# Prompt attention of a hybrid decoder step: ScalarE and VectorE copy the transposed probabilities first in a step

## The chip, the cores and the metric

The kernel runs on one core of a Trainium2 chip. The core's engines work side by side, each through its own list of instructions in the order of the program, and wait for one another by semaphores: TensorE (PE in the profile, PEld for its weight loads), VectorE (DVE), ScalarE (ACT), GpSimd (POOL) and SyncE (SP), which issues transfers. The metric is the device time of one execution in microseconds (us); the smaller the better.

## What is computed

The reference is one layer of a decoder: a projection, a gated linear recurrence, sparse attention in three branches, a merge and a feed-forward block, for a prompt of 512 tokens and for 8 samples with caches. The change lies in the attention of the prompt alone. With 512 keys and a window of 512, the prompt's selected and window branches are causal softmax attention over all blocks of 128 keys up to the token's own:

```
def masked_softmax(s, mask):
    s = jnp.where(mask, s.astype(jnp.float32), NEG)
    e = jnp.where(mask, jnp.exp(s - jnp.max(s, axis=-1, keepdims=True)), 0.0)
    return e / jnp.maximum(jnp.sum(e, axis=-1, keepdims=True), 1e-30)
...
def gqa_attend(q, k, v, mask):
    s = jnp.einsum('bntgrd,bnsgd->bngrts', q, k) * ATT_SCALE
    p = masked_softmax(s, mask)
    return jnp.einsum('bngrts,bnsgd->bntgrd', p.astype(v.dtype), v), p
```

The results of the three branches are weighted by gates and summed; the weights of the gates are multiplied into the probabilities here.

## The kernel before

The kernel is one hand-ordered program: each engine has a list of its own, and semaphores written out by hand tie the lists together. The prompt's attention is a loop of 64 steps (NU). A step is one tile of 128 queries (i), one pair of key groups (gp), one head of each (r) and one branch (br); the two heads of a step are its halves, e = 0 and e = 1. STEPS goes through the tiles in two rounds: first tiles 3 and 0 in turn, then tiles 2 and 1, two steps of one tile and then two of the other:

```
TILES = ((3, 0), (2, 1))
STEPS = [(i, gp, r, br) for ij in TILES for gp in range(2) for r in range(R) for i in ij for br in range(2)]
```

So the widths of the keys (128 times i + 1) go 512, 512, 128, 128 over and over in the first 32 steps, and 384, 384, 256, 256 in the last 32. Four steps are called a period here, a step of 512 or 384 a wide one, and the steps of a period have places 0 to 3.

What happens to step n:
- PE writes the masked scores of both halves into two banks of PSUM, which alternate from step to step (`masked_scores`, L2084 for the mask and L2086).
- DVE takes the maximum of both halves in one instruction (L1495), and signals it by `nm_ok`.
- ACT takes the exponentials of the two halves, with their sums (L1022), and signals `p_ok`.
- DVE takes the reciprocal of the sums (L1500, signal `cf_ok`) and multiplies half 0 by it and by the gate (L1503, signal `pn_ok[0]`); POOL does the same to half 1 (L784, signal `pn_ok[1]`).
- PE transposes half 0 into bank 4 and half 1 into bank 5, 128 keys at a time (L2119, signal `t_ok` after each half). There is one bank for each half, so a half is overwritten only after the copy of the step before (`pT_ok`).
- ACT copies half 0 out of bank 4 (L1032, `pT_ok[0]`), DVE half 1 out of bank 5 (L1509, `pT_ok[1]`).
- PE multiplies the values (`values`, L2073, and L2067 for the compressed branch in every second step, signal `pv_ok`), and after every second step DVE copies the result out (`heads_out`, L1481 and L1482, signal `on_ok`).

The engines work on different steps at a time. With TLAG = 2 and VLAG = 3, round n of PE's list is: scores of step n, transposing of step n - 2, values of step n - 3. Round n of ACT's list is: exponentials of n, copy of n - 2. Round n of DVE's list is: results of n - 4 (when n is odd), maximum of n, reciprocal and weighting of n - 1, copy of n - 2. POOL goes step by step after `cf_ok`. Every 16 steps (NQ) the compressed scores of the next quarter are worked in between: `c_scores` and `c_probs` on DVE, L2047 and `c_transposes` on PE, `c_exp` and `c_evac` on ACT. Four times DVE also copies queries of the samples (`sample_queries`). After the loop PE goes on with the attention of the samples.

Of the kernel before, what the change touches and what calls it, by code (L numbers as in the profile page):

```python
# [17 lines left out]
ACT = mybir.ActivationFunctionType  # L18
AX = mybir.AxisListType

P = 128
# [63 lines left out]
def wait(eng, semaphore, value):  # L85

    if value > 0:
        eng.wait_ge(semaphore, value)


def build(nc, x_p, x_s, cache_c, cache_s, ptab, win_kv, st_hg, st_cv, w_in, lb_lg, hg_g, w_out, w_up,
# [3 lines left out]
    with ctx:  # L95
# [437 lines left out]
        def sbanks(n):  # L533

            return 2 * ((n + 1) % 2)
# [317 lines left out]
        def _(act):  # L853
# [160 lines left out]
                if u == U_NQ + 5:  # L1014
                    c_exp(0)
            for n in range(NU + TLAG):
                if n < NU:
                    w = (STEPS[n][0] + 1) * P
                    act.wait_ge(nm_ok, n + 1)
                    wait(act, t_ok, 2 * (n - 2))  # L1020
                    for e in range(2):
                        ins = a.activation(pr[n % 3][e][:, 0:w], ps[:, sbanks(n) + e, 0:w], ACT.Exp, bias=nmx[:, n % 4, e:e + 1],  # L1022
                                           accum_out=ssm[:, n % 4, e:e + 1])
                    ins.then_inc(p_ok, 1)
                m = n - TLAG
                if m >= 0:
                    i = STEPS[m][0]
                    if m % NQ == 0:
                        c_evac(m // NQ)
                    act.wait_ge(t_ok, 2 * m + 1)  # L1030
                    wait(act, pv_ok, m - 1)
                    a.activation(pT[m % 2][0][:, 0:i + 1, :], ps[:, 4, 0:(i + 1) * P].rearrange("p (j t) -> p j t", t=P),  # L1032
                                 ACT.Copy).then_inc(pT_ok[0], 1)
                if n % NQ == NQ - 3 and n < NU - 3:
                    c_exp(n // NQ + 1)

# [168 lines left out]
        def _(dve):  # L1205
# [281 lines left out]
            for n in range(NU + VLAG + 1):  # L1487
                m = n - VLAG - 1
                if m >= 0 and m % 2:
                    heads_out(m)  # L1490
                if n < NU:
                    w = (STEPS[n][0] + 1) * P
                    dve.wait_ge(sc_ok, n + 1)
                    wait(dve, p_ok, n - 3)
                    v.tensor_reduce(nmx[:, n % 4, :], ps[:, sbanks(n):sbanks(n) + 2, 0:w], AX.X, ALU.max, negate=True).then_inc(nm_ok, 1)  # L1495
                m = n - 1
                if 0 <= m < NU:
                    i, gp, r, br = STEPS[m]
                    dve.wait_ge(p_ok, m + 1)
                    v.reciprocal(ssm[:, m % 4, :], ssm[:, m % 4, :]).then_inc(cf_ok, 1)  # L1500
                    dve.wait_ge(cf_ok, m + 1)
                    w = pr[m % 3][0][:, 0:(i + 1) * P]
                    v.tensor_scalar(w, w, ssm[:, m % 4, 0:1], gv[:, i, 8 * gp + r, 1 + br:2 + br], ALU.mult, ALU.mult).then_inc(pn_ok[0], 1)  # L1503
                m = n - TLAG
                if 0 <= m < NU:
                    i = STEPS[m][0]
                    dve.wait_ge(t_ok, 2 * m + 2)
                    wait(dve, pv_ok, m - 1)
                    v.tensor_copy(pT[m % 2][1][:, 0:i + 1, :], ps[:, 5, 0:(i + 1) * P].rearrange("p (j t) -> p j t", t=P)).then_inc(pT_ok[1], 1)  # L1509
                if n % NQ == NQ - 4 and n < NU - 4:  # L1510
                    c_scores(n // NQ + 1)
                if n % NQ == NQ - 2 and n < NU - 2:
                    c_probs(n // NQ + 1)
                if n in (6, 10, 22, 26):
                    sample_queries(n // NQ, int(n % NQ == 10))
# [918 lines left out]
```

## Time and profile before

| | us |
|---|---|
| median of 3 runs | 1722.35 |
| the runs | 1716.12 to 1727.54 |
| the profiled execution | 1722.62 |
| its span, first to last instruction | 1720.9 |
| PE busy | 1646.8 (96% of the span) |
| DVE busy | 907.5 (53%) |
| ACT busy | 540.4 (31%) |
| POOL busy | 571.4 (33%) |

The loop of 64 steps takes the stretch from about 557 to 748 us of the span. A busy PE is not PE at its peak, since matmuls overlap in its pipeline; what a matmul group takes is best read from the start of one group to the start of the next. Line numbers (L1509) are those of the kernel before; the change moves some of them.

### The profile page before, as it was taken

Reading aid. Unit: us, or ns where it says so; the run is one execution under the profiler, and the core shown is the slowest. Engines: PE = TensorE matmul, PEld = TensorE weight load, DVE = VectorE, ACT = ScalarE, POOL = GpSimd, SP = SyncE. Lnnn points to the kernel's source line nnn. Section 1 sums busy time; section 2 is a strip of 40 time slices with the busy share of each in tenths; the row PEclk is TensorE's granted clock in tenths of the full one; section 3 lists DMA queues with packets and bytes.
Section 4 is the critical chain, followed back from the end, with each engine's and each line's share of the span. In section 5 each row is a group of like instructions: output and inputs, shape, how many; then the busy total and the mean of one; then the engine's idle time right before and its main releaser. Section 6 shows DMA issues by size and latency. Waiting matters only on the chain.

```text
span 1720.9 us, 25318 instructions
## 1 busy us (share of the span) xinstructions
PE 1646.8 (96%) x9368; PEld 1137.5 (66%) x9368; DVE 907.5 (53%) x1672; ACT 540.4 (31%) x1309; POOL 571.4 (33%) x630
## 2 busy tenths in 40 slices
PE   7999999999999889988999999999799999999998
PEld 5677777777877555556777777764677777753333
DVE  6788788861001777764555542333577777740002
ACT  3223233322111445545666641112222222220101
POOL 2333323221000234257776521400455565520000
PEclk9999999998999999999999999999899999999999
DMA  8787787846260000048999963420422233221211
GB/s 268 261 271 248 264 271 269 289 167 215 70 157 3 11 17 23 2 118 272 298 286 293 285 215 98 132 86 19 122 74 74 75 83 85 65 74 41 82 46 55
DMA packets 201013, 248.78 MB, mean 145 GB/s; under 512 B 32201, under 2 KB 173850, under 8 KB 192538
## 3 DMA queue, kind: packets, MB, share of 16 engines
q1 hardware_dynamic: 178556, 137.70, 27.3%
q0 software_dynamic: 21248, 109.46, 18.6%
q8 instruction: 76, 1.25, 0.3%
q14 instruction: 45, 0.37, 0.1%
q10 hardware_dynamic: 1088, 0.00, 0.0%
HBM read 236.09 MB, written 19.29 MB: 148 GB/s over the span
## 4 chain that ended last, share of the span: by engine, by line
PE 85%; DVE 7%; DMA 3%; issue 2%; ACT 1%; POOL 0%; SPq 0%; ACTq 0%; DVEq 0%; POOLq 0%
PE ps L2272 23%; PE ps L1815 10%; PE ps L2401 9%; PE ps L1826 5%; PE ps L2177 4%; PE ps L2226 4%; PE ps L2190 4%; PE ps L2027 4%; PE ps L2339 4%; DMA mem<-in_cache_cmp_kv,pidx 3%; PE ps L2119 2%; DVE mem L1302 2%; PE ps L2073 2%; PE ps L2086 2%; PE ps L2234 2%
## 5 line engine op out<-in xcount | busy, mean ns | idle before, releaser
L2272 PE MATMUL ps<-mem 128*128 128x288 f32 x1296 | 324.7, 408 | 3.0 <-DMA mem<-in_w_up 3.0
L2272 PEld LDWEIGHTS ps<-mem 128*128 128x128 f32 x1296 | 245.5, 191 | 69.9 <-DMA mem<-in_w_up 3.1
L1815 PE MATMUL ps<-mem 128*128 128x288 f32 x1024 | 257.9, 410 | 1.0 <-DVE mem L1237 1.0
L1815 PEld LDWEIGHTS ps<-mem 128*128 128x128 f32 x1024 | 192.0, 190 | 56.8 <-issue 4.6
L775 POOL DMA_INDIRECT mem<-in_cache_sel_kv,sidx x192 | 182.5, 951 | 68.4 <-issue 52.2
L1302 DVE TENSOR_TENSOR mem<-mem 128x2048 f32<-128x2048 f32 x56 | 147.8, 2640 | 51.1 <-DMA mem<-in_cache_cmp_kv,pidx 51.0
L2401 PE MATMUL ps<-mem 128*128 128x512 f32 x352 | 162.0, 604 | 0.0
L729 POOL DMA_INDIRECT mem<-in_cache_cmp_kv,pidx x56 | 56.0, 999 | 226.4 <-DVE mem L1302 175.7
L2401 PEld LDWEIGHTS ps<-mem 128*128 128x128 f32 x352 | 63.5, 189 | 80.1 <-issue 80.0
L784 POOL TENSOR_SCALAR mem<-mem,ssm,gate 128x512 f32<-128x512 f32 (+3 forms) x43 | 33.5, 780 | 235.4 <-DVE ssm L1500 235.4
L1601 DVE TENSOR_TENSOR mem<-ps,mem 128x512 f32<-128x512 f32 x64 | 44.2, 691 | 99.6 <-PE ps L2190 82.8
L1749 DVE SCALAR_TENSOR_TENSOR mem<-mem,cpar 128x592 f32<-128x592 f32 x88 | 93.3, 1081 | 1.6
L2226 PEld LDWEIGHTS ps<-ident,mem 128*128 128x128 f32 x576 | 62.4, 141 | 36.6 <-issue 35.8
L1826 PE MATMUL ps<-mem 128*128 128x256 f32 x384 | 85.9, 385 | 0.0
L1022 ACT ACTIVATE mem<-ps,nmx 128x128 f32<-128x128 f32 (+3 forms) x107 | 55.7, 526 | 90.5 <-DVE nmx L1495 90.4
L2177 PE MATMUL ps<-mem 128*64 128x128 f32 (+1 forms) x1216 | 84.0, 279 | 0.0
L1826 PEld LDWEIGHTS ps<-mem 128*128 128x128 f32 x384 | 73.5, 193 | 11.6 <-issue 1.5
L2226 PE MATMUL ps<-ident,mem 128*128 128x128 f32 x576 | 78.7, 280 | 2.0 <-issue 2.0
L1495 DVE TENSOR_REDUCE nmx<-ps 128x2 f32<-128x1024 f32 (+3 forms) x64 | 52.7, 824 | 40.9 <-PE ps L2086 39.6
L842 POOL COPY mem<-mem 128x2 f32<-128x2 f32 x44 | 32.1, 729 | 126.1 <-issue 102.7
L2177 PEld LDWEIGHTS ps<-mem 128*64 128x64 f32 (+1 forms) x1216 | 64.7, 136 | 13.1 <-issue 12.3
L1075 ACT ACTIVATE mem<-ps 128x512 f32<-128x512 f32 x96 | 52.1, 594 | 51.7 <-PE ps L2226 44.9
(391 smaller groups left out, 2620.3 us busy)
## 6 DMA issues: line engine op xcount, KB each, us to landing
mem<-in_cache_sel_kv SPq DMA_DIRECT2D x320, 128.0 KB
mem<-in_w_up SPq DMA_DIRECT2D x44, 512.0 KB, 5.2
mem<-in_w_in SPq DMA_DIRECT2D x32, 512.0 KB, 5.9
mem<-in_w_in SPq DMA_DIRECT2D x14, 1024.0 KB, 10.0
mem<-in_w_down SPq DMA_DIRECT2D x10, 1024.0 KB, 5.1
mem<-in_state_win_kv SPq DMA_DIRECT2D x16, 512.0 KB
out<-in_state_win_kv POOLq DMA_DIRECT2D x8, 1008.0 KB, 15.3
mem<-in_x_prompt SPq DMA_DIRECT2D x8, 512.0 KB, 5.5
```

What stands on the lines that cost most here:

```text
L775: pool.indirect_dma_start(kring[kq % NKR][:, j, :], None, pool_rows, bass.IndirectOffsetOnAxis(sidx[:, i:i + 1], 0)).then_inc(pg_g[kq % NK ...
L1302: ins = v.tensor_tensor(acc, acc, crot[u % 2], ALU.add)
L1749: ins = v.scalar_tensor_tensor(o, e, cpar[:, q, k:k + 1], o, ALU.mult, ALU.add)
L1815: mm = t.matmul(ps[:, 2 * (u % 2) + a, 0:NHF], lhs(k), hT[:, k, a * NHF:(a + 1) * NHF], start=(k == 0), stop=(k == KD - 1))
L1826: mm = t.matmul(ps[0:n, 2 * (u % 2) + a, 0:WB], hT[:, k, i * P:i * P + n], w[:, k, :], start=(k == 0), stop=(k == KD - 1))
L2027: mm = t.matmul(ps[:, 2 * (u % 2) + a, 0:NHF], lhs(k), hT[:, k, a * NHF:(a + 1) * NHF], start=(k == 0), stop=(k == KD - 1))
L2177: mm = t.matmul(out[gp * S:(gp + 1) * S, br * P:(br + 1) * P], pTs[m % 2][0:rows_in, j, gp * S:(gp + 1) * S], values, start=False, stop=(c ...
L2190: mm = t.matmul(out, qbd[:, b, gp, :], kTs[kq % 3][gp], start=True, stop=True)
L2226: mm = t.transpose(ps[:, bank, j * P:(j + 1) * P], kring[kq % NKR][:, j, gp * P:(gp + 1) * P], ident[:, :])
L2272: mm = t.matmul(ps[:, bank, 0:NHF], lhs[:, k, :], rhs[:, k, :], start=(first and k == 0), stop=(k == KD // 2 - 1), skip_group_check=True)
L2339: mm = t.matmul(out, ohg[:, k, i * P:i * P + n], ws[:, k % 2, a * 512:(a + 1) * 512], start=(k == 0), stop=(k == order[-1]))
L2401: mm = t.matmul(ps[:, bank, :], gT[:, k, i * P:i * P + n], ws[:, k - k0, :], start=(k == 0), stop=(k == NF - 1))
```

## The change

Two pieces of code trade places inside their loops, with their waits. On ACT the copy of step n - 2 (and `c_evac`, which stands ahead of it in every sixteenth round) now comes ahead of the exponentials of step n. On DVE the copy of step n - 2 now comes after `heads_out` and ahead of the maximum of step n; it stood behind the weighting of step n - 1. Nothing is added or removed, no instruction has another size, and the lists of PE, POOL and SP are the same.

```
--- before.py
+++ after.py
@@ -1014,14 +1014,6 @@
                 if u == U_NQ + 5:
                     c_exp(0)
             for n in range(NU + TLAG):
-                if n < NU:
-                    w = (STEPS[n][0] + 1) * P
-                    act.wait_ge(nm_ok, n + 1)
-                    wait(act, t_ok, 2 * (n - 2))
-                    for e in range(2):
-                        ins = a.activation(pr[n % 3][e][:, 0:w], ps[:, sbanks(n) + e, 0:w], ACT.Exp, bias=nmx[:, n % 4, e:e + 1],
-                                           accum_out=ssm[:, n % 4, e:e + 1])
-                    ins.then_inc(p_ok, 1)
                 m = n - TLAG
                 if m >= 0:
                     i = STEPS[m][0]
@@ -1031,6 +1023,14 @@
                     wait(act, pv_ok, m - 1)
                     a.activation(pT[m % 2][0][:, 0:i + 1, :], ps[:, 4, 0:(i + 1) * P].rearrange("p (j t) -> p j t", t=P),
                                  ACT.Copy).then_inc(pT_ok[0], 1)
+                if n < NU:
+                    w = (STEPS[n][0] + 1) * P
+                    act.wait_ge(nm_ok, n + 1)
+                    wait(act, t_ok, 2 * (n - 2))
+                    for e in range(2):
+                        ins = a.activation(pr[n % 3][e][:, 0:w], ps[:, sbanks(n) + e, 0:w], ACT.Exp, bias=nmx[:, n % 4, e:e + 1],
+                                           accum_out=ssm[:, n % 4, e:e + 1])
+                    ins.then_inc(p_ok, 1)
                 if n % NQ == NQ - 3 and n < NU - 3:
                     c_exp(n // NQ + 1)
 
@@ -1488,6 +1488,12 @@
                 m = n - VLAG - 1
                 if m >= 0 and m % 2:
                     heads_out(m)
+                m = n - TLAG
+                if 0 <= m < NU:
+                    i = STEPS[m][0]
+                    dve.wait_ge(t_ok, 2 * m + 2)
+                    wait(dve, pv_ok, m - 1)
+                    v.tensor_copy(pT[m % 2][1][:, 0:i + 1, :], ps[:, 5, 0:(i + 1) * P].rearrange("p (j t) -> p j t", t=P)).then_inc(pT_ok[1], 1)
                 if n < NU:
                     w = (STEPS[n][0] + 1) * P
                     dve.wait_ge(sc_ok, n + 1)
@@ -1501,12 +1507,6 @@
                     dve.wait_ge(cf_ok, m + 1)
                     w = pr[m % 3][0][:, 0:(i + 1) * P]
                     v.tensor_scalar(w, w, ssm[:, m % 4, 0:1], gv[:, i, 8 * gp + r, 1 + br:2 + br], ALU.mult, ALU.mult).then_inc(pn_ok[0], 1)
-                m = n - TLAG
-                if 0 <= m < NU:
-                    i = STEPS[m][0]
-                    dve.wait_ge(t_ok, 2 * m + 2)
-                    wait(dve, pv_ok, m - 1)
-                    v.tensor_copy(pT[m % 2][1][:, 0:i + 1, :], ps[:, 5, 0:(i + 1) * P].rearrange("p (j t) -> p j t", t=P)).then_inc(pT_ok[1], 1)
                 if n % NQ == NQ - 4 and n < NU - 4:
                     c_scores(n // NQ + 1)
                 if n % NQ == NQ - 2 and n < NU - 2:
```

On DVE this is one period of the first round of tiles before, from round 5 to round 7; L1481 and L1482 copy the results out, L1495 is the maximum, L1500 the reciprocal, L1503 the weighting, L1509 the copy of half 1. The waits stand in brackets.

```order
L1481 COPY mem<-ps 64x128 [waits pv_ok]
L1482 COPY mem<-ps 64x128
L1495 TENSOR_REDUCE nmx<-ps 128x2 [waits p_ok,sc_ok]
L1500 RECIPROCAL ssm<-ssm 128x2 [waits p_ok]
L1503 TENSOR_SCALAR mem<-mem,ssm,gate 128x512 [waits cf_ok]
L1509 COPY mem<-ps 128x128 [waits pv_ok,t_ok]
L1495 TENSOR_REDUCE nmx<-ps 128x2 [waits p_ok,sc_ok]
L1500 RECIPROCAL ssm<-ssm 128x2 [waits p_ok]
L1503 TENSOR_SCALAR mem<-mem,ssm,gate 128x512 [waits cf_ok]
L1509 COPY mem<-ps 128x512 [waits pv_ok,t_ok]
```

A maximum and the reciprocal after it stand here between two copies, and the copy that waits for PE's transposing (`t_ok`) is the last of a round.

On DVE the same rounds with the change; the maximum is now L1501, the reciprocal L1506, the weighting L1509 and the copy of half 1 L1496.

```order
L1481 COPY mem<-ps 64x128 [waits pv_ok]
L1482 COPY mem<-ps 64x128
L1496 COPY mem<-ps 128x128 [waits pv_ok,t_ok]
L1501 TENSOR_REDUCE nmx<-ps 128x2 [waits p_ok,sc_ok]
L1506 RECIPROCAL ssm<-ssm 128x2 [waits p_ok]
L1509 TENSOR_SCALAR mem<-mem,ssm,gate 128x512 [waits cf_ok]
L1496 COPY mem<-ps 128x512 [waits pv_ok,t_ok]
L1501 TENSOR_REDUCE nmx<-ps 128x2 [waits p_ok,sc_ok]
L1506 RECIPROCAL ssm<-ssm 128x2 [waits p_ok]
L1509 TENSOR_SCALAR mem<-mem,ssm,gate 128x512 [waits cf_ok]
```

The copy of step n - 2 now stands ahead of the maximum of step n and of the reciprocal and weighting of step n - 1, which all queue behind its wait.

On ACT, before, the rounds 4 to 6; L1022 is an exponential (two a step), L1032 the copy of half 0.

```order
L1022 ACTIVATE mem,ssm<-ps,nmx 128x512 [waits t_ok,nm_ok]
L1022 ACTIVATE mem,ssm<-ps,nmx 128x512
L1032 ACTIVATE mem<-ps 128x128 [waits pv_ok,t_ok]
L1022 ACTIVATE mem,ssm<-ps,nmx 128x512 [waits t_ok,nm_ok]
L1022 ACTIVATE scanm,ssm<-ps,nmx 128x512
L1032 ACTIVATE mem<-ps 128x128 [waits pv_ok,t_ok]
```

The copy stands behind exponentials that wait for DVE's maximum (`nm_ok`).

On ACT the same rounds with the change; the exponential is now L1031, the copy L1024.

```order
L1024 ACTIVATE mem<-ps 128x128 [waits pv_ok,t_ok]
L1031 ACTIVATE mem,ssm<-ps,nmx 128x512 [waits t_ok,nm_ok]
L1031 ACTIVATE mem,ssm<-ps,nmx 128x512
L1024 ACTIVATE mem<-ps 128x128 [waits pv_ok,t_ok]
L1031 ACTIVATE mem,ssm<-ps,nmx 128x512 [waits t_ok,nm_ok]
L1031 ACTIVATE scanm,ssm<-ps,nmx 128x512
```

Each copy has moved from behind its round's two exponentials to ahead of them.

## Rows read from the trace of the kernel before

**Rows 1.** The page: shares of the chain that ended last, by engine.

```profile
PE 85%; DVE 7%; DMA 3%; issue 2%; ACT 1%; POOL 0%; SPq 0%; ACTq 0%; DVEq 0%; POOLq 0%
```

**Rows 2.** Waits of PE, 557 to 748 us: total us, times, longest us.

```profile
PE ps L2119 <- ACT mem L1032: 13.8, 25, 1.6
```

**Rows 3.** Timeline of PE, first round of tiles: start us, us, group, [idle before <-releaser].

```profile
565.81 0.28 PE L2084 MATMUL ps<-penb,identb 128*128 128x128 bf16 x2
...
572.89 1.84 PE L2119 MATMUL ps<-ident,mem 128*128 128x128 f32 x8 [1.02 <-ACT mem L1032]
...
578.63 0.28 PE L2084 MATMUL ps<-penb,identb 128*128 128x128 bf16 x2
...
580.27 1.09 PE L2073 MATMUL ps<-mem 128*64 128x128 f32 x16
581.30 0.28 PE L2084 MATMUL ps<-penb,identb 128*128 128x128 bf16 x2
...
588.73 0.44 PE L2067 MATMUL ps<-mem 128*64 128x128 f32 x4
...
589.98 0.28 PE L2084 MATMUL ps<-penb,identb 128*128 128x128 bf16 x2
```

**Rows 4.** Timeline of all engines where the loop begins.

```profile
560.54 1.03 POOL L784 TENSOR_SCALAR mem<-mem,ssm,gate 128x512 f32<-128x512 f32 x1 [153.95 <-DVE ssm L1500]
...
560.99 1.30 PE L2119 MATMUL ps<-ident,mem 128*128 128x128 f32 x8 [0.69 <-DVE mem L1503]
...
561.62 0.42 PEld L2119 LDWEIGHTS ps<-ident,mem 128*128 128x128 f32 x4 [0.22 <-POOL mem L784]
...
562.45 0.68 DVE L1509 COPY mem<-ps 128x512 f32<-128x512 f32 x1
...
563.05 0.41 DVE L1495 TENSOR_REDUCE nmx<-ps 128x2 f32<-128x256 f32 x1
563.38 0.15 DVE L1500 RECIPROCAL ssm<-ssm 128x2 f32<-128x2 f32 x1
...
563.64 0.52 POOL L784 TENSOR_SCALAR scanm<-scanm,ssm,gate 128x128 f32<-128x128 f32 x1 [0.55 <-DVE ssm L1500]
```

**Rows 5.** Timeline of DVE, a narrow copy and the maximum after it.

```profile
584.48 0.28 DVE L1509 COPY mem<-ps 128x128 f32<-128x128 f32 x1
584.74 0.42 DVE L1495 TENSOR_REDUCE nmx<-ps 128x2 f32<-128x256 f32 x1
```

**Rows 6.** Groups by shape, 557 to 745 us: busy us, mean ns of one, idle before.

```profile
L1495 DVE TENSOR_REDUCE nmx<-ps 128x2 f32<-128x1024 f32 x15 | 18.4, 1224 | 17.0 <-PE ps L2086 16.9
...
L1495 DVE TENSOR_REDUCE nmx<-ps 128x2 f32<-128x768 f32 x16 | 15.3, 958 | 10.2 <-PE ps L2086 9.6
...
L1495 DVE TENSOR_REDUCE nmx<-ps 128x2 f32<-128x512 f32 x16 | 11.1, 692 | 5.2 <-PE ps L2086 4.9
...
L784 POOL TENSOR_SCALAR mem<-mem,ssm,gate 128x384 f32<-128x384 f32 x11 | 9.5, 865 | 13.7 <-DVE ssm L1500 13.7
...
L1509 DVE COPY mem<-ps 128x384 f32<-128x384 f32 x16 | 8.8, 552 | 0.5 <-PE ps L2119 0.4
...
L784 POOL TENSOR_SCALAR mem<-mem,ssm,gate 128x256 f32<-128x256 f32 x10 | 6.9, 690 | 19.9 <-DVE ssm L1500 19.9
...
L1509 DVE COPY mem<-ps 128x256 f32<-128x256 f32 x15 | 6.3, 417 | 0.5 <-PE ps L2119 0.5
```

**Rows 7.** Timeline of PE, second round of tiles.

```profile
716.21 0.63 PE L2119 MATMUL ps<-ident,mem 128*128 128x128 f32 x4 [0.23 <-ACT mem L1032]
...
721.68 0.44 PE L2067 MATMUL ps<-avm,mem 128*64 128x128 f32 x4
...
724.36 0.88 PE L2073 MATMUL ps<-mem 128*64 128x128 f32 x12
...
726.53 0.63 PE L2119 MATMUL ps<-ident,mem 128*128 128x128 f32 x4 [0.23 <-ACT mem L1032]
```

**Rows 8.** Windows, 573 to 574 us: us, busy us of each engine, PEclk, DMA share, GB/s.

```profile
573.00:574.00 1.00, 1.00 (x6) 1.00 (x6) 0.36 (x1) 0.53 (x5) 0.91 (x1) 0.51 0.00 0
```

## The prediction

> **What bounds the kernel now.** I read the chain that ended last, then the waits of the stretch that the change touches, then the timeline of one period there. The chain is PE for 85% of the span [rows 1], so a change counts only as far as it moves PE. Within the loop of 64 steps the one large wait of PE is for ACT's copy of half 0: 13.8 us in 25 waits [rows 2]. Its cause can be followed in the order of the lists. ACT's copy of step n - 3 stands behind the exponentials of step n - 1, these need DVE's maximum of n - 1, and that needs scores which PE wrote one round ago; PE has meanwhile done what lies between and must transpose into the bank that the copy should have emptied. At one such place, 572.89, PE stands still for 1.02 us [rows 3]. A period of the first round of tiles, from scores to scores, takes 589.98 - 578.63 = 11.35 us [rows 3]; in the second round it takes 726.53 - 716.21 = 10.32 us [rows 7]. The 13.8 us are 0.86 us in each of the 16 periods, so PE is close to its own work there, and they are about the most that the loop can give.
>
> **The change, ACT's half.** The copy of half 0 no longer waits for a maximum; it starts when PE has transposed half 0. The exponentials move behind it. A copy is put ahead of them, and they are wanted only a round later (by the reciprocal on DVE, and by the scores two steps on, which use the same banks). By itself this half removes the 13.8 us and adds nothing on the path.
>
> **DVE's half.** Here the move shortens the distance between two things that PE and DVE do for each other. Before, the copy of half 1 of step n - 2 came last in a round: the maximum of step n and the reciprocal of n - 1 were done while PE still transposed n - 2. POOL's weighting of half 1, which starts from that reciprocal, then had more than a round of PE's work as its cover. Now maximum, reciprocal and weighting queue behind a copy that waits for PE to end the transposing of n - 2. Behind the reciprocal POOL weights half 1 of n - 1, and PE can't end the transposing of n - 1 before that. So one step closes a ring: end of transposing, copy, maximum, reciprocal, POOL, transposing of half 1, next end of transposing. While it goes round, PE has only the values of n - 3, the scores of n + 1 and half 0 to do. A step takes the longer of the ring and of PE's work.
>
> The ring's links, first for widths 512 and 128:
> - a hand-over from engine to engine: 0.05 us, as from POOL's end at 560.54 + 1.03 = 561.57 to PE's start at 561.62 [rows 4];
> - copy to maximum: 0.60 wide (562.45 to 563.05, rows 4: the next instruction starts 0.08 before the copy's end), 0.26 narrow (584.48 to 584.74) [rows 5];
> - maximum to reciprocal: 1.22 - 0.08 = 1.14 wide [rows 6], 0.33 narrow (563.05 to 563.38) [rows 4];
> - reciprocal to POOL's start: 0.26 (563.38 to 563.64) [rows 4];
> - POOL: 1.03 wide, 0.52 narrow [rows 4];
> - transposing half 1: four blocks from 561.62 to the group's end at 560.99 + 1.30 = 562.29, so 0.67; the four loads take 0.42, so a block less is 0.105 less: 0.56 for three, 0.46 for two, 0.35 for one [rows 4].
>
> The four places of a period. The widths of copy and maximum are those of steps n - 2 and n, those of POOL and transposing that of n - 1:
> - place 0 (narrow copy, wide maximum, narrow POOL): 0.05 + 0.26 + 1.14 + 0.26 + 0.52 + 0.05 + 0.35 = 2.63. PE's own work there: values 581.30 - 580.27 = 1.03, scores and a narrow transposing 580.27 - 578.63 = 1.64, together 2.67 [rows 3]. PE ends last: 2.67.
> - place 1 (narrow, wide, wide): 0.05 + 0.26 + 1.14 + 0.26 + 1.03 + 0.05 + 0.67 = 3.46.
> - place 2 (wide, narrow, wide): 0.05 + 0.60 + 0.33 + 0.26 + 1.03 + 0.05 + 0.67 = 2.99.
> - place 3 (wide, narrow, narrow): 2.16 by the ring; PE's work is 589.98 - 588.73 = 1.25 for the values with the compressed branch and 1.64 as at place 0, 2.89 [rows 3]. PE ends last: 2.89.
>
> For places 1 and 2 PE needed, with its waits of before, 11.35 - 2.67 - 2.89 = 5.79 together, against 6.45 of the ring. The period becomes 2.67 + 3.46 + 2.99 + 2.89 = 12.01 us, 0.66 more than 11.35.
>
> In the second round of tiles, with the same 0.08 taken off: copies 0.47 and 0.34, maxima 0.88 and 0.61, POOL 0.865 and 0.69 [rows 6]. Place 0: 0.05 + 0.34 + 0.88 + 0.26 + 0.69 + 0.05 + 0.46 = 2.73. Place 1: the same with 0.865 and 0.56, 3.01. Place 2: 0.05 + 0.47 + 0.61 + 0.26 + 0.865 + 0.05 + 0.56 = 2.87. Place 3: ring 2.59, PE 724.36 - 721.68 = 2.68 [rows 7], so 2.68. Together 11.29, 0.97 more than 10.32. PE's whole period less place 3 leaves 7.64 us for the other three, against 8.61 of the ring, so there the ring rules.
>
> **What lies beside.** The two copies of `heads_out` and those of `sample_queries` stand between DVE's weighting and its next copy; there DVE would wait for POOL and PE anyway (POOL's part of place 1 alone is 1.03 us and the transposing behind it 0.67), so they cost nothing while the ring rules. The three later blocks of compressed scores stop DVE before as after. I take their difference as 0; bounds are one difference between two places of the ring each, 3 x (3.46 - 2.67) = 2.4 us either way. POOL's early gathers stand behind a weighting, about a us each, with a step to spare. The lists of PE, POOL and SP keep their order, so no transfer moves except with the stage.
>
> **The sum.** The ring first closes at step 2, so 7.5 periods of the first kind and 8 of the second: 7.5 x 0.66 + 8 x 0.97 = 5.0 + 7.8 = 12.7 us. What follows the loop starts when the loop ends, and PE is the chain there too, so I let all of it through. Against the profiled execution, 1722.62 us, which is the median (1722.35) within 0.3 us, that makes 1735.3; I say **1735**. The links are the weak point: with hand-overs twice as long two links in some 47 steps where the ring rules add 2 x 0.05 x 47 = 4.7 us, and as much less if they cost nothing. With the blocks of compressed scores that gives 1728 to 1742 for this case.
>
> **The clock.** The period that begins at 565.81 takes 578.63 - 565.81 = 12.82 us in place of 11.35 [rows 3]: right behind PE's wait of 1.02 us the granted clock goes down, with 0.51 over the microsecond from 573 [rows 8], the level of 1.2 GHz. It costs 1.47 us. The loop has three such stretches, all in the first round of tiles; they are in the 1722.62, and the main case leaves their number as it is.
>
> **Rivals.**
> - *The clock falls in each of the eight periods of the first round.* The ring leaves PE idle for 12.01 - (11.35 - 0.86) = 1.5 us a period, against 0.86 on average before, next to the same transposings. Five more stretches at 1.47 give 7.4 us: 1742. For it: the fall follows a wait of this length. Against: it came in three periods only, though the waits are in all of them.
> - *No low clock.* The idle time is now in two pieces a period, at places 1 and 2, and no piece is longer than the 1.02 us of before; the three stretches don't come back, and the sum is 3 x 1.47 = 4.4 us lower, 1731. For it: the one row of a fall follows the longer wait. Against: two waits in neighbouring steps add up to more than one.
>
> The Trainium skill (TensorE: Matmul & The Clock Gate, "Why this matters for your kernels") asks only that there be no long idle gap between bursts; by that neither kernel's gaps should matter, which is the second of these rivals, but rows 8 show a fall behind a gap of one us. Another section of that page ("A second HAM failure mode: psum-queue depth-cycling") tells of a kernel in which short idle times, often enough, let the clock go back and forth; rows 8 fit that better, and it speaks against this change, as in the first rival.
>
> - *The ring is covered, and only ACT's half counts.* If DVE's and POOL's links overlapped PE's work so far that the ring took no more than 11.35 - 0.86 = 10.49 us a period, PE would run without the waits for ACT: 1722.6 - 13.8 = 1709, faster. It decides from a ring of 11.35 down. For it: 0.66 us a period is 6% of links added by hand. Against: every link is one instruction that waits for the one before it, and each has its row.
> - *The two cancel.* With the links 0.2 us shorter a step the period stays, and the waits for ACT turn into waits for DVE and POOL at the same length: 1722, within 5.
> - *Something longer.* Half 1's weighting also waits behind a gather, or a block of compressed scores stops the whole ring twice: 3 us at several places, 1750.
>
> **How the numbers follow.** Main case 0.46, clock falls more often 0.16, no low clock 0.07, cancelled 0.15, ring covered 0.10, longer 0.06. The prediction is the main case's, 1735. From 1720 to 1745 the range holds the main case with its bounds, the clock's and nearly all of the cancelled one; left out are the covered ring and the longest, less than 0.2 with the tails. One per cent, 17.2 us, is about what a measurement of this kernel tells from no change. Over 1739.6: the longer case, most of the one with the falling clock, and a little of the main one: 0.26. Under 1705.1 lies only the far end of the covered ring: 0.04. Within 1%: 0.70.
>
> **What the new profile would show.** In the waits of the loop PE's wait for ACT's copy falls from 13.8 us to near nothing, and in its place stand waits of PE's transposing for DVE's weighting of half 0 and, right behind, for POOL's of half 1 (L784, behind the same reciprocal), together some 1 us at place 1 and a little less at place 2. DVE's copy waits for PE's transposing in nearly every step. The period from scores to scores is 12.0 us, then 11.3. Wrong would be this: periods of 10 us with PE's waits gone (the ring is covered); more than three stretches of the low clock; PE waiting for ACT as before; or the loop longer by 13 us and the end not later.

## The result and the profile after

The changed kernel takes 1737.24 us (median of 4 runs, 1736.44 to 1741.97), the kernel before 1719.23 us beside it (4 runs, 1715.46 to 1727.54). The ratio is 1.0109, with a 95% interval of 1.0085 to 1.0132: slower by 18 us. The profiled execution took 1737.11 us with a span of 1735.3 us.

The time that a profiled execution needs ahead of the loop differs by some 10 us between executions of these kernels (the scores of step 1 start anywhere from 551.25 to 561.70 us), so loops are compared by themselves here: from the scores of step 1 to the first group of the next stage (PE L2130). Before, that is 557.66 to 748.15, 190.5 us; after, 553.97 to 761.99, 208.0 us. The loop is 17.5 us longer, about all of the difference.

The page, shares of the chain that ended last by engine; beside [rows 1] PE keeps its 85%, DVE goes from 7 to 9% and ACT leaves the chain:

```profile
PE 85%; DVE 9%; DMA 3%; issue 2%; POOL 1%; ACT 0%; SPq 0%; DVEq 0%; POOLq 0%; ACTq 0%
```

Waits of all engines in the loop, 557 to 765 us (total us, times, longest us):

```profile
DVE mem L1496 <- PE ps L2119: 56.5, 54, 4.0
...
PE ps L2119 <- DVE mem L1509: 18.6, 31, 1.2
...
PE ps L2067 <- DVE mem L1482: 8.2, 10, 1.9
...
PEld ps L2119 <- POOL mem L784: 0.9, 4, 0.3
```

PE's wait for ACT's copy, 13.8 us in [rows 2], is gone. In its place PE waits for DVE's weighting of half 0 (L1509) before it can transpose, 18.6 us in 31 places, and longer than before for the results that DVE copies out (L1482: 8.2 us, before 4.6). DVE's copy of half 1 (L1496) waits for PE in 54 of 64 steps: each waits for the other in turn. POOL is named for next to nothing, though its way is the longer by a little, as the next piece and pool_cut show.

One period of the first round of tiles, PE's timeline (start us, us, group, idle before and who ended it):

```profile
574.95 0.28 PE L2084 MATMUL ps<-penb,identb 128*128 128x128 bf16 x2
...
581.50 0.66 PE L2119 MATMUL ps<-ident,mem 128*128 128x128 f32 x4 [0.86 <-DVE mem L1509]
...
584.49 1.21 PE L2119 MATMUL ps<-ident,mem 128*128 128x128 f32 x8 [0.76 <-DVE mem L1509]
586.00 0.44 PE L2067 MATMUL ps<-mem 128*64 128x128 f32 x4 [0.30 <-DVE mem L1482]
...
587.24 0.28 PE L2084 MATMUL ps<-penb,identb 128*128 128x128 bf16 x2
```

From scores to scores 12.29 us, against 11.35 in [rows 3], with two waits at the steps where the widths are 512. In the second round a period runs from 683.14 to 694.30, 11.16 us, against 10.32 in [rows 7].

The ring in one piece, timeline of all engines:

```profile
580.71 0.16 DVE L1506 RECIPROCAL ssm<-ssm 128x2 f32<-128x2 f32 x1
...
580.90 0.55 DVE L1509 TENSOR_SCALAR mem<-mem,ssm,gate 128x512 f32<-128x512 f32 x1
580.97 1.04 POOL L784 TENSOR_SCALAR scanm<-scanm,ssm,gate 128x512 f32<-128x512 f32 x1 [2.15 <-DVE ssm L1506]
...
582.06 0.66 PE L2119 MATMUL ps<-ident,scanm 128*128 128x128 f32 x4
...
582.75 0.69 DVE L1496 COPY mem<-ps 128x512 f32<-128x512 f32 x1 [1.31 <-PE ps L2119]
...
583.69 0.16 DVE L1506 RECIPROCAL ssm<-ssm 128x2 f32<-128x2 f32 x1
```

From reciprocal to reciprocal one step goes 580.71 to 583.69, 2.98 us. Two ways lead from the reciprocal to the transposing of half 1 at 582.06. One goes over POOL, which ends at 580.97 + 1.04 = 582.01, a hand-over of 0.05 us ahead of 582.06. The other goes over DVE's weighting, which ends at 581.45, and the transposing of half 0, which PE starts at 581.50; its four blocks take 0.49 us where half 1 isn't held up (581.63 to 582.12 in pool_cut), so PE would be through with them at 581.99. POOL's way is longer by some 0.1 us only. PE's idle time lies ahead of half 0, so it is booked on DVE and not on POOL.

Where the 17.5 us come in, by the starts of the scores (PE L2084) in both traces:

| steps | before, us | after, us | more |
|---|---|---|---|
| 1 to 4 | 8.15 | 8.79 | 0.64 |
| 4 to 12 | 24.17 | 24.48 | 0.31 |
| 12 to 20, compressed scores | 26.82 | 31.01 | 4.19 |
| 20 to 28 | 24.17 | 24.51 | 0.34 |
| 28 to 36, compressed scores | 25.73 | 29.22 | 3.49 |
| 36 to 44 | 20.65 | 22.32 | 1.67 |
| 44 to 52, compressed scores | 25.04 | 28.85 | 3.81 |
| 52 to 60 | 20.65 | 22.31 | 1.66 |
| 60 to the end | 15.11 | 16.53 | 1.42 |

Three stretches of eight steps carry 11.5 of the 17.5 us, those in which the compressed scores are worked in. The first of them, timeline of all engines; L1464 to L1473 are `c_probs`, L1482 the second copy of `heads_out`:

```profile
598.89 0.90 DVE L1464 TENSOR_TENSOR mem<-mem,cm 128x128 f32<-128x128 f32 x2
...
601.06 0.42 DVE L1473 TENSOR_TENSOR mem<-mem,cst 128x256 f32<-128x256 f32 x1
...
601.69 0.29 DVE L1482 COPY mem<-ps 64x128 f32<-64x128 f32 x1
...
602.13 0.69 PE L2067 MATMUL ps<-mem 128*64 128x128 f32 x4 [1.77 <-DVE mem L1482]
...
604.46 0.39 PE L2084 MATMUL ps<-penb,identb 128*128 128x128 bf16 x2
```

and windows there (us, busy us of PE, PEld, DVE, ACT, POOL, granted clock, DMA share, GB/s):

```profile
601.00:602.00 1.00, 0.00 (x0) 0.00 (x0) 0.94 (x4) 0.00 (x0) 0.00 (x0) 0.88 0.00 0
602.00:603.00 1.00, 0.87 (x8) 0.90 (x10) 0.98 (x3) 0.00 (x0) 0.00 (x0) 0.50 0.00 0
...
608.00:609.00 1.00, 1.00 (x15) 0.83 (x11) 1.00 (x2) 0.03 (x1) 0.00 (x0) 0.71 0.00 0
```

DVE spends 598.89 to 601.48 on the compressed probabilities before it copies results out; PE stands still for 1.77 us, and the clock falls to 0.50, the level of 1.2 GHz, until about 608.6. The step from 604.46 to the next scores at 608.99 takes 4.53 us; the same work at the full clock takes 577.62 - 574.95 = 2.67. So it goes twice more, from the microseconds 656 and 707 on. The low clock of before, in plain periods [rows 8], does not come back there: over 570 to 590 and 610 to 650 us the granted clock is 1.00.

### The profile page after: what moved, and what is told of

Its sections match the earlier page's. It is cut to its first block, busy times and chain, and to the rows that moved or that the text cites. A ratio compares the mean times of both kernels' runs of the same rounds, so it can differ in the third digit from the quotient of the medians.

```text
span 1735.3 us, 25318 instructions
## 1 busy us (share of the span) xinstructions
PE 1653.8 (95%) x9368; PEld 1136.5 (65%) x9368; DVE 912.6 (53%) x1672; ACT 546.0 (31%) x1309; POOL 578.1 (33%) x630
## 3 DMA queue, kind: packets, MB, share of 16 engines
q8 instruction: 76, 1.25, 0.3%
## 4 chain that ended last, share of the span: by engine, by line
PE 85%; DVE 9%; DMA 3%; issue 2%; POOL 1%; ACT 0%; SPq 0%; DVEq 0%; POOLq 0%; ACTq 0%
PE ps L2272 23%; PE ps L1815 10%; PE ps L2401 9%; PE ps L1826 5%; PE ps L2177 4%; PE ps L2226 4%; PE ps L2190 4%; PE ps L2027 4%; PE ps L2339 4%; PE ps L2119 3%; DVE mem L1302 2%; DMA mem<-in_cache_cmp_kv,pidx 2%; PE ps L2234 2%; PE ps L2086 2%; PE ps L2073 2%
## 5 line engine op out<-in xcount | busy, mean ns | idle before, releaser
L1815 PEld LDWEIGHTS ps<-mem 128*128 128x128 f32 x1024 | 192.6, 191 | 57.2 <-issue 4.6
L1302 DVE TENSOR_TENSOR mem<-mem 128x2048 f32<-128x2048 f32 x56 | 151.7, 2710 | 56.0 <-DMA mem<-in_cache_cmp_kv,pidx 55.9
L2226 PE MATMUL ps<-ident,mem 128*128 128x128 f32 x576 | 79.6, 282 | 0.6 <-issue 0.6
L1031 ACT ACTIVATE mem<-ps,nmx 128x128 f32<-128x128 f32 (+3 forms) x107 | 55.7, 525 | 76.5 <-DVE nmx L1501 76.5
L2177 PEld LDWEIGHTS ps<-mem 128*64 128x64 f32 (+1 forms) x1216 | 64.7, 136 | 13.1 <-issue 12.3
L2119 PE MATMUL ps<-ident,mem 128*128 128x128 f32 x268 | 47.5, 295 | 18.9 <-DVE mem L1509 18.6
```

What stands on the lines that cost most here:

```text
L1302: ins = v.tensor_tensor(acc, acc, crot[u % 2], ALU.add)
L1815: mm = t.matmul(ps[:, 2 * (u % 2) + a, 0:NHF], lhs(k), hT[:, k, a * NHF:(a + 1) * NHF], start=(k == 0), stop=(k == KD - 1))
L2119: mm = t.transpose(ps[:, 4 + e, j * P:(j + 1) * P], pr[m % 3][e][:, j * P:(j + 1) * P], ident[:, :])
L2177: mm = t.matmul(out[gp * S:(gp + 1) * S, br * P:(br + 1) * P], pTs[m % 2][0:rows_in, j, gp * S:(gp + 1) * S], values, start=False, stop=(c ...
L2226: mm = t.transpose(ps[:, bank, j * P:(j + 1) * P], kring[kq % NKR][:, j, gp * P:(gp + 1) * P], ident[:, :])
```

## Experiments

The runs were made in three series, and ratios are to the kernel before in the same series: 1720.15 us in the first (act_half to probs_later), 1719.34 in the second (act_half_probs_later to pool_cut), 1719.61 in the third. Loops are measured as above; before 190.5 us, after 208.0. What follows the loop takes 971.8 to 975.4 us in the profiled executions, so a gain of a few us in the loop need not be seen in the time.

| run | time, us | ratio, 95% interval | loop, us |
|---|---|---|---|
| act_half | 1705.33 | 0.9919 (0.9896 to 0.9942) | 176.7 |
| dve_half | 1791.36 | 1.0418 (1.0385 to 1.0452) | 260.6 |
| max_last | 1737.15 | 1.0101 (1.0071 to 1.0131) | 202.8 |
| probs_later | 1731.00 | 1.0064 (1.0045 to 1.0082) | 196.6 |
| act_half_probs_later | 1706.54 | 0.9940 (0.9927 to 0.9954) | 172.6 |
| max_half | 1723.88 | 1.0026 (1.0009 to 1.0044) | 192.6 |
| pool_cut | 1732.50 | 1.0093 (1.0071 to 1.0115) | 200.8 |
| weights_cut | 1724.23 | 1.0024 (1.0007 to 1.0041) | 193.1 |
| act_half_again | 1707.67 | 0.9940 (0.9918 to 0.9961) | 176.7 |
| act_half_probs_later_again | 1703.47 | 0.9906 (0.9890 to 0.9922) | 172.6 |

**ACT's half alone.** The kernel before, with only ACT's list changed:

```
             for n in range(NU + TLAG):
-                if n < NU:
...
-                    ins.then_inc(p_ok, 1)
                 m = n - TLAG
...
+                if n < NU:
...
+                    ins.then_inc(p_ok, 1)
```

> ACT's half alone: ACT copies half 0 ahead of its exponentials, DVE's list is that of before. Theory (the loss is the ring that DVE's half closes; ACT's half only takes away PE's wait of 13.8 us): the loop falls by 10 to 15 us, periods near 10.5 and 9.9 us, the end near 1708, ratio 0.990 to 0.995 of before. Rival (ACT's half itself hurts, since the exponentials now start behind a copy that waits for PE): at or above before, ratio 1.000 or more. Rival (the two halves only count together): equal to before.

The loop is 13.8 us shorter. That this is to the tenth the wait that [rows 2] showed is luck: other waits stand in its place in part, here over 555 to 765 us,

```profile
PE ps L2067 <- DVE mem L1482: 6.8, 7, 1.7
PE ps L2119 <- DVE mem L1503: 3.3, 7, 0.7
```

against 4.6 and 0.7 before, and in return the three stretches of low clock are gone, some 4.4 us by the prediction's 1.47 each: the granted clock is 1.00 over the whole loop. Two period starts of its PE timeline:

```profile
563.60 0.28 PE L2084 MATMUL ps<-penb,identb 128*128 128x128 bf16 x2
...
574.04 0.29 PE L2084 MATMUL ps<-penb,identb 128*128 128x128 bf16 x2
```

A period takes 10.44 us in place of 11.35. This half is a gain; what makes the change slower is the other.

**DVE's half alone.** The kernel before, with only DVE's list changed:

```
                     heads_out(m)
+                m = n - TLAG
+                if 0 <= m < NU:
...
+                    wait(dve, pv_ok, m - 1)
...
                 if n < NU:
...
-                m = n - TLAG
-                if 0 <= m < NU:
...
-                    wait(dve, pv_ok, m - 1)
...
```

> DVE's half alone: the copy of half 1 stands ahead of the maximum, ACT's list is that of before. Theory (rings between PE and the copies): now ACT's copy of half 0 closes a longer ring, end of transposing, DVE's copy, maximum, two exponentials, ACT's copy, transposing of both halves; by the rows of the links 3.85, 4.6, 3.8 and 3.0 us at places 0 to 3, about 15.2 us a period in both rounds of tiles, so the loop takes about 55 us longer than with both halves, near 1790. Rival (the loss is only DVE's copy standing ahead of other work, whatever ACT does): like both halves together, 1735 to 1742, since ACT's half is worth nothing once DVE's is the bound.

Waits of PE, 555 to 815 us:

```profile
PE ps L2119 <- ACT mem L1032: 62.4, 50, 2.5
```

The loop is 70 us longer. ACT's copy still stands behind exponentials that wait for the maximum, and the maximum now waits for PE, so ACT's copy is in the ring as well. That the total met the expectation is in part luck: the two periods of steps 4 to 12 take 35.8 us and those of 36 to 44 take 29.0, where 15.2 a period was expected in both rounds, and the granted clock is at 0.50 in much of the first round (all of 575 to 584 us, for one). How much of the 70 us is the clock's, no run here separates. The halves don't add up: -13.8 and +70.1 give +17.5 together, because ACT's half takes this longer ring apart and leaves the shorter one.

**The maximum behind the weighting.** The changed kernel, with reciprocal and weighting ahead of the maximum:

```
-                if n < NU:
-                    w = (STEPS[n][0] + 1) * P
-                    dve.wait_ge(sc_ok, n + 1)
...
                 m = n - 1
                 if 0 <= m < NU:
...
                     w = pr[m % 3][0][:, 0:(i + 1) * P]
...
+                if n < NU:
+                    w = (STEPS[n][0] + 1) * P
+                    dve.wait_ge(sc_ok, n + 1)
...
```

> Both halves, and DVE's maximum of step n moved behind the reciprocal and weighting of step n - 1, so that a round of DVE is copy, reciprocal, weighting, maximum. The ring keeps the copy and POOL but loses the maximum (1.14 and 0.33 us, 0.88 and 0.61). Theory (ring): places 1 and 2 shorten until PE's work or the exponentials, which now start a weighting later, hold them; periods about 11.3 and 10.2 us, the loop back near that of before, 1715 to 1725. Rival (the loss is not that ring but the blocks of compressed scores and the clock): those stand where they stood, so 1733 or more.

This missed: as slow as the changed kernel. Waits of PE, 555 to 765 us:

```profile
PE ps L2067 <- DVE mem L1482: 11.5, 19, 2.3
PE ps L2084 <- ACT mem L1031: 6.7, 10, 1.2
PE ps L2084 <- ACT scanm L1031: 3.6, 6, 1.0
```

PE's wait for the weighting has left the list (0.7 us remain), so taking the maximum out of the ring opened it. The loop is 5.2 us shorter than the changed kernel's, the time is not. A maximum that is late makes the exponentials late, and PE's scores two steps on, which use the banks that these read, wait for them: 10.3 us, 1.03 us in one piece at 573.57. The periods from steps 4 and 36 are 12.07 and 10.66 us; those from steps 8 and 24 take 13.2, for the low clock comes in them too (0.50 over 588 to 591 and 643 to 645 us). The wait moved into a second ring, maximum, exponentials, scores; I had forecast none there.

**Half of the maximum.** The changed kernel with the maximum over the first half of the keys:

```
-                    v.tensor_reduce(nmx[:, n % 4, :], ps[:, sbanks(n):sbanks(n) + 2, 0:w], AX.X, ALU.max, negate=True).then_inc(nm_ok, 1)
+                    v.tensor_reduce(nmx[:, n % 4, :], ps[:, sbanks(n):sbanks(n) + 2, 0:w // 2], AX.X, ALU.max, negate=True).then_inc(nm_ok, 1)
```

> Both halves, and DVE takes its maximum over the first half of the keys of a step only (the softmax is shifted by another number, the work of all other instructions is the same). The link from maximum to reciprocal shrinks from 1.14 to about 0.61 and from 0.33 to 0.2 us in the first round of tiles, from 0.88 to 0.47 and 0.61 to 0.33 in the second. Theory (the maximum is a link of the ring): periods of 12.2 and 11.2 us become about 11.4 and 10.3, the loop about 12 us shorter than with both halves, 1723 to 1727. Rival (the maximum is covered and the copies' waits alone make the loss): 1735 to 1738.

The loop is 15.4 us shorter than after, and PE's wait at L2119 falls from 18.6 us to

```profile
PE ps L2119 <- DVE mem L1509: 8.7, 18, 1.1
```

Some of it is the clock's, since two stretches of low clock are left of three; but the periods from steps 4 and 36, where no run of the two has any, fall from 12.19 and 11.16 to 11.53 and 10.27 us. With the order of the lists as in the changed kernel, a shorter maximum is a shorter step: it is a link.

**POOL's weighting cut.** The changed kernel; POOL weights 128 keys of half 1 in every step:

```
-                v = pr[m % 3][1][:, 0:(i + 1) * P]
+                v = pr[m % 3][1][:, 0:P]
```

> Both halves, and POOL weights only the first 128 keys of half 1 in every step (the rest of half 1 stays unweighted, so this leaves work out); 0.52 us in place of 0.52 to 1.04. Theory as predicted (POOL is the link of the ring between reciprocal and transposing): places 1 and 2 shorten by up to 0.5 and 0.35 us each, 13 to 15 us in the loop, near 1723. Rival (POOL has a twin beside it, DVE's weighting of half 0 and the transposing of half 0 that must come first, of the same length within 0.1 us): less than 3 us, 1734 to 1738.

Neither expectation was met: the loop is 7.2 us shorter, between less than 3 and 13 to 15. PE's two waits of the period stay (0.86 and 0.76), but the periods from steps 4 and 36 fall by 0.44 and 0.36 us, to 11.75 and 10.80. At place 1:

```profile
581.63 0.65 PE L2119 MATMUL ps<-ident,mem 128*128 128x128 f32 x4 [0.86 <-DVE mem L1509]
...
582.76 0.69 DVE L1496 COPY mem<-ps 128x512 f32<-128x512 f32 x1 [1.18 <-PE ps L2119]
```

From the start of the transposing to the copy it is 1.13 us, in the changed kernel 582.75 - 581.50 = 1.25. So POOL's way is the longer one, as predicted, but cutting it gains only some 0.12 us at a place, until the way over DVE's weighting holds PE. Nor did POOL's weighting shrink to the 0.52 us of the expectation at the wide places:

```profile
583.96 0.72 POOL L784 TENSOR_SCALAR mem<-mem,ssm,gate 128x128 f32<-128x128 f32 x1 [2.14 <-DVE ssm L1506]
```

The rest can be seen on DVE. After the weighting, `sample_queries` has four copies (L1442) in four of the periods of the first round. In the changed kernel, DVE's timeline:

```profile
584.46 0.89 DVE L1442 COPY mem<-mem 64x64 f32<-64x64 f32 x4
...
585.56 0.29 DVE L1482 COPY mem<-ps 64x128 f32<-64x128 f32 x1
585.88 0.69 DVE L1496 COPY mem<-ps 128x512 f32<-128x512 f32 x1
```

and with POOL's weighting cut:

```profile
584.47 0.56 DVE L1442 COPY mem<-mem 64x64 f32<-64x64 f32 x4
```

In the changed kernel the copy of half 1 follows on `heads_out` without a wait: these copies are on the path in that step, and with POOL's weighting cut the period is 586.93 - 575.08 = 11.85 us in place of 12.29. This run has four stretches of low clock in the loop, the changed kernel three.

**Both weightings cut.** As in pool_cut, and DVE weights 128 keys of half 0 in every step:

```
-                    w = pr[m % 3][0][:, 0:(i + 1) * P]
+                    w = pr[m % 3][0][:, 0:P]
```

> Both halves of the change, and the weighting of a step's half 0 on DVE and of its half 1 on POOL takes the first 128 keys alone; the other keys of the wide steps stay without their weight, so the output differs. In the trace of the changed kernel both ways from the reciprocal meet: DVE's weighting of half 0 (0.55 us wide) and the transposing of half 0 end at 582.06, POOL's weighting of half 1 (1.03) at 582.01. If the two ways are twins, cutting POOL alone gains little and cutting both gains at each of the two places in a period where the ring rules 0.55 - 0.28 = 0.27 us in the first round of tiles and some 0.15 in the second: 15 x 0.27 + 16 x 0.15 = 6.5 us below the kernel in which POOL alone is cut, the loop at 194 us (from scores of step 1; that kernel's loop is 7 us shorter than the changed one's 208), the whole 1722 to 1728. Rival: the weighting is no link at all and only copy and maximum are; then the loop stays at 201 and the whole at 1732.

A loop of 193.1 us (194 expected) and 1724.23 us. Waits of PE, 555 to 765 us:

```profile
PE ps L2119 <- DVE mem L1509: 12.8, 28, 0.9
```

Cutting DVE's weighting too takes 7.7 us more out of the loop. Part of that is the clock's: steps 28 to 36 alone give 3.2, since the low clock that pool_cut has there (0.50 over 654 to 660 us) does not come. The periods from steps 4 and 36 fall by another 0.39 and 0.33 us, to 11.36 and 10.47. So both ways from the reciprocal count: POOL's is the longer by some 0.1 us, and behind it stands DVE's. They are not independent either, for POOL's weighting of the same 128 keys now takes

```profile
581.37 0.52 POOL L784 TENSOR_SCALAR scanm<-scanm,ssm,gate 128x128 f32<-128x128 f32 x1 [2.15 <-DVE ssm L1506]
```

where it took 0.72 beside DVE's weighting of 512 keys.

**The compressed probabilities a round later.** The changed kernel:

```
-                if n % NQ == NQ - 2 and n < NU - 2:
+                if n % NQ == NQ - 1 and n < NU - 1:
```

> Both halves, and DVE's work on the compressed probabilities (c_probs) one round later in each quarter, so that it no longer stands ahead of heads_out in the round where PE waits for that. Theory (with the change, that block held back heads_out, PE stood still 1.8 us for it, and the clock went down for some 6.8 us behind it): the wait of PE for L1482 falls from 8.2 us to about 3, the low clock behind it goes, and the end comes 5 to 8 us earlier than with the change, 1729 to 1733. Rival (the block's 2.1 us lie in the ring wherever they stand): 1736 to 1738, with the wait at PE's transposing instead.

As expected in time; the loop is 11.4 us shorter, of which some 8 show in the ratio (1.0064 in place of 1.0109). The first of the places, in its PE timeline:

```profile
603.69 1.21 PE L2119 MATMUL ps<-ident,mem 128*128 128x128 f32 x8 [0.76 <-DVE mem L1509]
604.83 0.44 PE L2067 MATMUL ps<-mem 128*64 128x128 f32 x4
```

No wait at L2067, and the granted clock is 1.00 over the whole loop. The ring's own 0.76 is still there.

**ACT's half with the later probabilities**, the same line in the kernel act_half.

> ACT's half alone, and DVE's work on the compressed probabilities one round later in each quarter. Theory (that block stands ahead of heads_out and PE waits for it, with or without DVE's half): of the 6.8 us in which PE waits for L1482 in ACT's half alone, some 4 go; 1700 to 1703, and no low clock in the loop. Rival (without the ring there is slack for the block, so its place is of no account): equal to ACT's half alone, 1705.

By the time nothing is gained on act_half of the first series, though the loop is 4.1 us shorter. Both were run once more, beside each other:

> ACT's half of the change alone, once more, beside the same with the later compressed probabilities: ratio to the kernel before 0.991 to 0.993, 1704 to 1707.

> ACT's half alone with the compressed probabilities one round later, once more. In its trace the loop is 4.2 us shorter than with ACT's half alone (178.7 against 182.9 from the first scores). If that gain reaches the end, the time is 3 to 5 us below the kernel with ACT's half alone of the same call, near 1701; if the work after the loop gives it back, both are equal within 2 us.

The loops come out the same to 0.1 us, 176.7 and 172.6. The times of the third series differ by 4.2 us, as the loops do, those of the two series before by -1.2. What follows the loop takes 971.8 and 973.9 us in the traces of act_half, 975.1 and 974.8 with the later probabilities, so there 1 to 3 us are given back. I take as shown that ACT's half alone is faster than before, by 0.6 to 0.8% (the intervals reach from 0.4 to 1.0%), and leave open what the later probabilities add at the end.

## Why the prediction held, and which terms were off

**The sign and the mechanism held.** ACT's half is worth 13.8 us alone, as said, though some 4.4 of that is clock, which the prediction did not count there. DVE's half closes a ring of one step, and the ring takes more back than ACT's half gives: copy, maximum, reciprocal, weighting, transposing. That the time is 1737.24 where 1735 was forecast is partly luck, since the sum was made on 1722.6 and the kernel before came out at 1719.23 beside it. The increase was 12.7 by the sum and is 17.5 us in the loop, and two misses of opposite sign stand in it.

**The ring's places.** The copy of half 1 starts when the transposing ends, so its starts on DVE's timeline give each place, first round and second:

```profile
576.70 0.29 DVE L1496 COPY mem<-ps 128x128 f32<-128x128 f32 x1 [1.64 <-PE ps L2119]
...
579.37 0.29 DVE L1496 COPY mem<-ps 128x128 f32<-128x128 f32 x1 [0.17 <-PE ps L2119]
...
588.99 0.29 DVE L1496 COPY mem<-ps 128x128 f32<-128x128 f32 x1 [1.51 <-PE ps L2119]
...
684.90 0.42 DVE L1496 COPY mem<-ps 128x256 f32<-128x256 f32 x1 [1.00 <-PE ps L2119]
...
687.58 0.42 DVE L1496 COPY mem<-ps 128x256 f32<-128x256 f32 x1 [0.25 <-PE ps L2119]
...
690.55 0.56 DVE L1496 COPY mem<-ps 128x384 f32<-128x384 f32 x1 [1.09 <-PE ps L2119]
...
693.38 0.56 DVE L1496 COPY mem<-ps 128x384 f32<-128x384 f32 x1 [0.47 <-PE ps L2119]
...
696.06 0.42 DVE L1496 COPY mem<-ps 128x256 f32<-128x256 f32 x1 [0.99 <-PE ps L2119]
```

With 582.75 and 585.88 from the pieces above, the places take 2.67, 3.38, 3.13 and 3.11 us (forecast 2.67, 3.46, 2.99, 2.89), together 12.29 for 12.01. In the second round they take 2.68, 2.97, 2.83 and 2.68 (2.73, 3.01, 2.87, 2.68), together 11.16 for 11.29. Links added one by one from the rows of before were right to a tenth of a us at each place where the ring alone rules.

**POOL as a link.** The prediction led the ring over POOL. That is the longer way, and its length is right; but DVE's weighting with the transposing of half 0 is only some 0.1 us shorter, and this I had not weighed. A cure that speeds up POOL alone gains that 0.1 us at a place and no more, as pool_cut shows. The signs named waits for POOL right behind those for DVE; with so small a lead they hardly show.

**Copies "cost nothing while the ring rules".** This step failed. In the four plain periods of the first round, those with `sample_queries`, its four copies and the two of `heads_out` make DVE late, and PE waits 0.30 us more at L2067. Each such period is 12.2 to 12.3 us, 0.2 to 0.3 over the forecast of 12.01, some 1 us in all.

**The blocks of compressed scores.** Set at 0 within 2.4 us either way, this term was the largest miss. In the table above the three stretches with a block grow by 11.5 us; the ring's price for them, by the forecast, is 2 x 0.66 + 0.66 + 0.97 + 2 x 0.97 = 4.9. The other 6.6 us are, by an estimate from the rows here, the low clock behind `c_probs`. The wait itself is not new. `c_probs` stood right ahead of `heads_out` before as well, and PE waited there too, 1.44 us at the first block, none at the second and 1.09 at the third, where it now waits 1.77, 1.76 and 1.88. In the kernel before, PE's timeline at the first block:

```profile
599.67 1.06 PE L2119 MATMUL ps<-ident,mem 128*128 128x128 f32 x8 [1.60 <-ACT mem L1032]
...
604.21 0.44 PE L2067 MATMUL ps<-mem 128*64 128x128 f32 x4 [1.44 <-DVE mem L1482]
...
608.12 0.29 PE L2084 MATMUL ps<-penb,identb 128*128 128x128 bf16 x2
```

From this wait to the scores of step 17 PE takes 608.12 - 604.21 = 3.91 us there, and 608.99 - 602.13 = 6.86 in the changed kernel: 2.95 more for the same work. With 2.50 and 2.55 at the other two blocks that is 8.0 us of low clock, against one stretch in these steps before, some 1.5; this estimate leaves 6.5. That probs_later takes the wait and the low clock away and 11.4 us off the loop shows that `c_probs` sets both off. Not all of the 11.4 is due to the change: the same line takes 4.1 off the loop of act_half, which has the wait and no low clock.

**The clock.** The forecast left the three stretches as they are. They are three still, but that is luck, for they are others: the two in plain periods between steps 4 and 28 are gone, which is why these stretches grow by only 0.31 and 0.34 us where the two periods of a stretch add some 1.8, and the three behind `c_probs` cost more (8.0 us by the estimate above, 4.4 before). The rival with no low clock was right for plain periods, the one with more of it had the wrong place. Plain stretches end 2.54 us under the forecast, the blocks 6.60 above, the two ends of the loop 0.76 above: 12.71 - 2.54 + 6.60 + 0.76 = 17.53.

## What to carry to other kernels

Before a waiting instruction is moved ahead in an in-order list, follow what now queues behind it until it comes back to what it waits for: if the circle closes within one step, its links add up to the step's length, however little each engine is busy. The same move can be right on one engine and wrong on its neighbour, so the two are to be timed apart; here ACT's half is worth 0.6 to 0.8% by itself. And in a kernel that such a ring sets, work that comes once in many steps has no slack left to hide in: it is looked at place by place, not set at zero.

## What was not expected of the hardware

The length of one idle piece did not decide over the clock. Before, it fell to 0.51 behind 1.02 us ([rows 3], [rows 8]). In ACT's half alone PE stands still for 1.64 us at the place of `c_probs`, and the granted clock stays at 1.00, the level of 2.4 GHz. Its PE timeline:

```profile
595.46 0.44 PE L2067 MATMUL ps<-mem 128*64 128x128 f32 x4 [1.64 <-DVE mem L1482]
```

and its window:

```profile
594.00:596.00 2.00, 0.54 (x10) 0.57 (x12) 1.85 (x9) 0.21 (x2) 0.06 (x1) 1.00 0.00 0
```

In the changed kernel 1.77 us at that place bring it to 0.50, behind 0.72 us at 596.05 and 0.76 at 599.03. The Trainium skill tells of a kernel that idles briefly between groups of matmuls, often enough for the clock to go back and forth (TensorE: Matmul & The Clock Gate, "A second HAM failure mode: psum-queue depth-cycling"). That pieces close together count would fit these two cases, but not the kernel before: there PE stands still for 1.60 us at 599.67 and for 1.44 at 604.21, and the window from 600 reads

```profile
600.00:620.00 20.00, 17.74 (x169) 11.74 (x169) 14.74 (x41) 9.05 (x32) 5.81 (x8) 1.00 0.03 8
```

The two pieces of 0.86 and 0.76 us in each plain period of the changed kernel left the clock at 1.00 as well. What decides, no run here shows.

The first copy of 64 x 64 in `sample_queries` was seen to end right behind POOL's weighting. Per instruction (ns min/median/max, first and last start) in the changed kernel:

```profile
L1442 DVE COPY mem<-mem x16: 177/188/605, 572.2 to 640.6; 64x64 f32<-64x64 f32 x16
```

and with POOL's weighting cut:

```profile
L1442 DVE COPY mem<-mem x16: 176/187/282, 572.6 to 638.2; 64x64 f32<-64x64 f32 x16
```

In the period shown, the first of the four copies takes 0.57 us in the changed kernel, from 584.46 to 585.03, and POOL ends at 583.95 + 1.04 = 584.99; with the cut it takes 0.25 us, from 584.47 to 584.72, and POOL (0.72 us from 583.96) ends at 584.68. Both times the copy ends 0.04 us after POOL. POOL's weighting of 128 keys shows it the other way round: in pool_cut it takes 0.52, 0.58, 0.65 and 0.72 us beside DVE's weighting of 128, 256, 384 and 512 keys, and mostly ends 0.23 to 0.25 us after it. The Trainium skill (SBUF — State Buffer, "Who interferes with whom") has VectorE and GpSimd share a pair of ports that, in some of VectorE's modes, one of them holds for a whole instruction; these rows agree with it. The prediction had no term for it.
